# Third mixer branch and output product as split one-pass products, with the last two modulation units moved ahead

## The edit

Branch 1 and the output product are made of split one-pass products. The raw weights stay in ring slots 0 to 2 (branch weights, output weights, `mg5` and modulation units 10 and 11 are kept off the last slot). Their high parts go to the last slot (branch 1 and the second output unit) or to free places of the arena (first output unit), and their low parts are written over the raw weights. The activations are split from PSUM. Units 10 and 11 of the modulation, and their turning, stand after branch 0 and branch 2. The merge of the gates and the turning are done group by group. The store of the keys goes ahead of a wait on the GpSimd queue. The diff, without new semaphores and a counter's base:

```diff
@@ -200,24 +200,25 @@
             u(("br", l, b), ("y", l, b, 1, 1))
 
         branch(0)
+        mod(l, 10)
         p("cvT", l, 0), p("cvT", l, 1)
+        mod_turn(l, 10)
         for i in range(4):
             p("sc", l, 1, i)
         branch(2)
+        mod(l, 11)
         p("attT", l, 0)
+        mod_turn(l, 11)
         for i in range(4):
             p("PT", l, 1, i)
         p("attT", l, 1)
         for g in range(G):
             p("gbc", l, 0, g, 0), p("gbc", l, 0, g, 1)
         branch(1)
-        mod(l, 10)
         p("mT", l, 0, 0), p("mT", l, 0, 1)
-        mod_turn(l, 10)
-        mod(l, 11)
+        p("mix", l, 0, 0)
         p("mT", l, 1, 0), p("mT", l, 1, 1)
-        mod_turn(l, 11)
-        p("mix", l, 0, 0), p("mix", l, 0, 1), p("mix", l, 1, 0)
+        p("mix", l, 0, 1), p("mix", l, 1, 0)
         p("h2T", l, 0, 0), p("h2T", l, 0, 1)
         p("mix", l, 1, 1)
         u(("out", l, 0), ("mix", l, 1, 0)), u(("out", l, 1), ("mix", l, 1, 1))
@@ -271,6 +272,14 @@
 SLOT, NTH, BEFORE = [], [], []
 
 
+def keeps_off_last(name):
+
+    return name[0] in ("br", "out", "mg5") or (name[0] == "mod" and name[2] >= 10)
+
+
+LATE = 3 * 4
+
+
 def done_with(name):
 
     if name[0] in MSPLIT:
@@ -282,7 +291,7 @@
 
 for _i, _u in enumerate(UNITS):
     _in_dense = ("wg", 0) in UNITS[:_i + 1] and ("v", 1) not in UNITS[:_i + 1]
-    _held = [max([_j for _j in range(_i) if SLOT[_j] == _s], default=-1) for _s in range(XRING if _in_dense else RING)]
+    _held = [max([_j for _j in range(_i) if SLOT[_j] == _s], default=-1) for _s in range(XRING if _in_dense or keeps_off_last(_u) else RING)]
     SLOT.append(min(range(len(_held)), key=lambda _s: (done_with(UNITS[_held[_s]]) if _held[_s] >= 0 else -1, _held[_s], _s)))
     _same = [_j for _j in range(_i) if SLOT[_j] == SLOT[_i]]
     NTH.append(len(_same) + 1)
...
@@ -460,7 +469,8 @@
         yd_hi, yd_lo = hT_r[:, 0:D], hT_r[:, D:2 * D]
         z_r = nc.alloc_sbuf_tensor_at("z_r", [P, 256], F32R, offset=nc.lookup_mloc(z).addr)
         ST = z_r[:, 0:256]
-        ring_r = nc.alloc_sbuf_tensor_at("ring_r", [P, W], F32R, offset=nc.lookup_mloc(ring).addr + 4 * 3 * W)
+        ring_r = [nc.alloc_sbuf_tensor_at(f"ring_r{i}", [P, W], F32R, offset=nc.lookup_mloc(ring).addr + 4 * i * W)
+                  for i in range(RING)]
         arena_r = nc.alloc_sbuf_tensor_at("arena_r", [P, 27136], F32R, offset=nc.lookup_mloc(arena).addr)
         hg_hi, hg_lo = arena_r[:, 8192:9216], arena_r[:, 9216:10240]
         eT_hi, eT_lo = arena_r[:, 20992:24576], arena_r[:, 14336:17920]
@@ -469,6 +479,26 @@
         dT_hi, dT_lo = arena_r[:, 6144:6144 + 22 * T], arena_r[:, 6144 + 22 * T:17408]
 
         hm_lo = arena_r[:, 13312:15360]
+        att_hi, att_lo = arena_r[:, 12288:13312], arena_r[:, 18944:19968]
+        m_lo = (arena_r[:, 1024:2048], arena_r[:, 12288:13312])
+
+        def late_unit(l, u):
+
+            return (("br", l, 1), ("out", l, 0), ("out", l, 1))[u]
+
+        def late_raw(l, u, q):
+
+            b = SLOT[UIDX[late_unit(l, u)]] * W + q * PART
+            return slice(b, b + PART)
+
+        def late_part(l, u, q):
+
+            qs = slice(q * PART, (q + 1) * PART)
+            lo = ring_r[SLOT[UIDX[late_unit(l, u)]]][:, qs]
+            if u == 1:
+                b = (10240, 11264, 6144, 25088)[q]
+                return arena_r[:, b:b + PART], lo
+            return ring_r[RING - 1][:, qs], lo
 
         def early_part(j):
 
...
@@ -752,10 +782,10 @@
                                    qarg[:, 256 * n:256 * n + 256].rearrange("p (h v) -> p h v", h=HP))\
                         .then_inc(state_stored, 16)
                 na_loads(l)
+                await_copied(pool, "kbtok", l)
+                pool.dma_start(new_k[0, l].rearrange("t h d -> t (h d)"), kbtok).then_inc(kv_stored, 16)
                 await_product(pool, *(("attT", l, 1) if l else ("oT", l, 1)))
                 load_ln(ln1[l], l, 0)
-                await_copied(pool, "kbtok", l)
-                pool.dma_start(new_k[0, l].rearrange("t h d -> t (h d)"), kbtok).then_inc(kv_stored, 16)
                 if l == DEPTH - 1:
                     load_router()
                 await_product(pool, "h2T", l, 1, 1)
...
@@ -1070,11 +1100,18 @@
                         for n in range(2):
                             tokens_times(("y", l, b, g, n), (lambda k, g=g: src(g, k)), w, ks=4, n0=512 * n)
 
+                def late_part_ready(u, q):
+
+                    pe.wait_ge(late_lo, LATE * l + 4 * u + q + 1)
+                    return late_part(l, u, q)
+
                 copied("oT", l, 0), copied("oT", l, 1)
                 branch(0, lambda g, k: o[:, g * 512 + k * P:g * 512 + (k + 1) * P])
+                mod_unit(l, 10, mrow)
                 for g in range(G):
                     copied("cvtok", l, g)
                     turned(("cvT", l, g), [acc[:, g * 512 + j * P:g * 512 + (j + 1) * P] for j in range(4)])
+                mod_turn(l, 10, mrow)
                 copied("kctxT", l)
                 for i in range(4):
                     o_ = claim("sc", l, 1, i)
@@ -1088,6 +1125,7 @@
 
                 copied("cvT", l, 0), copied("cvT", l, 1)
                 branch(2, lambda g, k: acc[:, g * 512 + k * P:g * 512 + (k + 1) * P])
+                mod_unit(l, 11, mrow)
 
                 def na_values(g):
                     o_ = claim("attT", l, g)
@@ -1105,6 +1143,7 @@
                     full(ins, "attT", l, g)
 
                 na_values(0)
+                mod_turn(l, 11, mrow)
                 pe.wait_ge(P_ready, G * l + 2)
                 for i in range(4):
                     turned(("PT", l, 1, i), [Pm[:, (4 * i + j) * P:(4 * i + j + 1) * P] for j in range(4)])
@@ -1121,20 +1160,30 @@
 
                 gate_rows(0, diag1)
                 copied("attT", l, 0), copied("attT", l, 1)
-                branch(1, lambda g, k: attT[:, g * 512 + k * P:g * 512 + (k + 1) * P])
-                mod_unit(l, 10, mrow)
-
                 for g in range(G):
+                    ys = [(claim("y", l, 1, g, n), slice(512 * n, 512 * n + 512)) for n in range(2)]
+                    for k in range(4):
+                        ks = slice(g * 512 + k * P, g * 512 + (k + 1) * P)
+                        inss = split_mm(ys, att_hi[:, ks], att_lo[:, ks], *late_part_ready(0, k), k == 0, k == 3)
+                    for n in range(2):
+                        full(inss[n], "y", l, 1, g, n)
+
+                def gated_turned(g):
                     pe.wait_ge(m_ready, G * l + g + 1)
                     for h in range(2):
                         turned(("mT", l, g, h), [gates[:, g * 3 * D + (4 * h + j) * P:g * 3 * D + (4 * h + j + 1) * P]
                                                  for j in range(4)])
-                    mod_turn(l, 10 + g, mrow)
-                    if g == 0:
-                        mod_unit(l, 11, mrow)
 
                 def mixed(g, n):
-                    tokens_times(("mix", l, g, n), hTk(g), arrived(("out", l, n)))
+
+                    copied("mT", l, g, 0), copied("mT", l, g, 1)
+                    o_ = claim("mix", l, g, n)
+                    for k in range(KD):
+                        w_hi, w_lo = late_part_ready(1 + n, k // 2)
+                        ins = split_mm([(o_, slice((k % 2) * 512, (k % 2 + 1) * 512))],
+                                       hT_r[:, k * T + g * P:k * T + (g + 1) * P], m_lo[g][:, k * P:(k + 1) * P],
+                                       w_hi, w_lo, k == 0, k == KD - 1)[0]
+                    full(ins, "mix", l, g, n)
 
                 def normed_turned(g):
                     pe.wait_ge(x_ready, 2 * G * l + g + 1)
@@ -1152,10 +1201,10 @@
                     for h in range(2):
                         turned(("htok", g, h), [hTk(g)(4 * h + j) for j in range(4)])
 
-                copied("mT", l, 0, 0), copied("mT", l, 0, 1)
-                mixed(0, 0), mixed(0, 1)
-                copied("mT", l, 1, 0), copied("mT", l, 1, 1)
-                mixed(1, 0)
+                gated_turned(0)
+                mixed(0, 0)
+                gated_turned(1)
+                mixed(0, 1), mixed(1, 0)
                 normed_turned(0)
                 mixed(1, 1)
...
@@ -1570,6 +1619,14 @@
                 for i in range(2):
                     take(PT[:, i * 512:(i + 1) * 512], ("PT", l, 0, i))
                 norm_sqrt(2)
+                mod_rows(l, 10, mrow)
+
+                def late_high(u, q):
+
+                    name = late_unit(l, u)
+                    if q == 0:
+                        sc.wait_ge(w_loaded[SLOT[UIDX[name]]], 16 * NTH[UIDX[name]])
+                    act_(late_part(l, u, q)[0], ring[:, late_raw(l, u, q)], ACT.Copy).then_inc(late_hi, 1)
 
                 for g in range(G):
 
@@ -1579,29 +1636,45 @@
                                    ACT.Silu, scale=vecs[:, 64 * l + 52 + j:64 * l + 53 + j],
                                    bias=vecs[:, 64 * l + 56 + j:64 * l + 57 + j])
                     free(ins, "cvT", l, g)
```

(112 more changed lines are left out.)

## The computation

```python
mod = silu(cond) @ w_mod + b_mod                # 1024 -> 6144: 12 units of 512 columns in the kernel
h = x * (1 + sc1) + sh1
z = h @ w_in                                    # feeds three branches and the gates mg
y_a = (gla(...) * silu(ra)) @ w_br_gla          # 512 -> 1024, branch 0
y_b = attention(...) @ w_br_na                  # 512 -> 1024, branch 1, the third in the kernel's order
y_c = conv_module(...) @ w_br_cv                # 512 -> 1024, branch 2
g = sigmoid(mg)
m = g[:, :, 0] * y_a + g[:, :, 1] * y_b + g[:, :, 2] * y_c
mix = m @ w_out                                 # 1024 -> 1024, the output product
x = layer_norm(alpha * x + g1 * mix)
h = x * (1 + sc2) + sh2
x = layer_norm(alpha * x + g2 * ffn(h))         # layer 0: dense SwiGLU, layer 1: top 2 of 8 experts
```

## Baseline

| | before |
|---|---|
| median of 3 runs | 1948.45 us (1948.41 to 1948.51) |
| profiled execution | 1948.2 us, its span 1946.0 us |
| TensorE matmuls busy | 1867.2 us (96%) |
| VectorE busy | 1461.6 us (75%) |
| ScalarE busy | 1140.7 us (59%) |
| float32 products (L798), share of the chain that ended last | 11% |
| stretch 275 to 345 us, layer 0: PE, DVE, ACT busy; clock; DMA | 67.55, 32.65, 20.32 us; 1.00; 160 GB/s |
| stretch 785 to 870 us, layer 1: PE, DVE, ACT busy; clock; DMA | 82.55, 44.09, 24.79 us; 0.98; 127 GB/s |

### Profiler output for the unedited kernel

The page is one execution under the profiler, slowest core; times in us unless marked ns, Lnnn a source line. Parts: engine busy times, 40 slices in busy tenths (PEclk is TensorE's granted clock), DMA queues, the critical chain, the costliest instruction groups (busy, mean ns, idle before and its releaser), DMA issues.

```text
span 1946.0 us, 25187 instructions
## 1 busy us (share of the span) xinstructions
PE 1867.2 (96%) x9103; PEld 1412.3 (73%) x9103; DVE 1461.6 (75%) x1806; ACT 1140.7 (59%) x1358; POOL 33.6 (2%) x58
## 2 busy tenths in 40 slices
PE   4999999999999999998999999999999999999995
PEld 1786455577868864545788888888888888888884
DVE  1446965554565479645998989989999899898997
ACT  2453223444435523321887878888788788787883
POOL 2000010000000000000000000000000000000000
PEclk9999999999999999998999999999999999999998
DMA  9566543476678354333899999999999999999991
GB/s 350 214 226 217 178 136 131 172 258 218 241 261 290 132 178 152 116 127 127 308 366 350 363 363 340 368 346 358 368 335 360 360 356 368 337 370 346 356 370 75
DMA packets 227186, 529.66 MB, mean 272 GB/s; under 512 B 4968, under 2 KB 7520, under 8 KB 227120
## 3 DMA queue, kind: packets, MB, share of 16 engines
q1 hardware_dynamic: 223136, 518.01, 73.8%
q0 software_dynamic: 3072, 8.78, 1.5%
q10 hardware_dynamic: 912, 1.97, 0.3%
HBM read 526.12 MB, written 2.62 MB: 272 GB/s over the span
## 4 chain that ended last, share of the span: by engine, by line
PE 88%; DVE 8%; ACT 2%; DMA 1%; issue 1%; ACTq 0%; SPq 0%; DVEq 0%
PE ps L868 20%; PE ps L870 20%; PE ps L869 20%; PE ps L798 11%; DVE arena L2007 3%; PE ps L819 2%; PE ps L822 2%; PE ps L821 2%; PE ps L1256 2%; PE ps L832 2%; PE ps L855 2%; PE ps L1277 1%; DMA ring<-in_w_mod 1%; PE ps L1119 1%; DVE arena L1918 0%
## 5 line engine op out<-in xcount | busy, mean ns | idle before, releaser
L2308 DVE TENSOR_TENSOR arena_r<-ring,arena_r 128x1024 fp32r<-128x1024 f32 x672 | 804.3, 1223 | 71.1 <-ACT arena_r L1711 35.6
L1711 ACT ACTIVATE arena_r<-ring 128x1024 fp32r<-128x1024 f32 x672 | 707.5, 1061 | 171.0 <-PE ps L870 161.3
L868 PE MATMUL ps<-arena_r 128*128 128x512 f32 (+1 forms) x1720 | 678.3, 394 | 12.8 <-DVE arena_r L1765 5.3
L869 PE MATMUL ps<-arena_r 128*128 128x512 f32 (+1 forms) x1720 | 669.3, 389 | 0.0
L870 PE MATMUL ps<-arena_r 128*128 128x512 f32 (+1 forms) x1720 | 625.9, 389 | 0.0
L868 PEld LDWEIGHTS ps<-arena_r 128*128 128x128 f32 x1720 | 324.8, 189 | 82.2 <-issue 15.0
L870 PEld LDWEIGHTS ps<-arena_r 128*128 128x128 f32 x1720 | 324.7, 189 | 68.1
L869 PEld LDWEIGHTS ps<-arena_r 128*128 128x128 f32 x1720 | 325.2, 189 | 64.2 <-issue 0.2
L1765 DVE TENSOR_TENSOR arena_r<-ring,arena_r 128x1024 fp32r<-128x1024 f32 (+1 forms) x134 | 158.7, 1193 | 167.5 <-ACT arena_r L1409 166.8
L1409 ACT ACTIVATE arena_r<-ring 128x1024 fp32r<-128x1024 f32 (+1 forms) x134 | 137.6, 1033 | 184.6 <-PE ps L870 132.4
L798 PE MATMUL ps<-ring,hT 128*128 128x512 f32 x512 | 224.1, 594 | 0.0
(11 more groups left out here) (252 smaller groups left out, 1254.2 us busy)
## 6 DMA issues: line engine op xcount, KB each, us to landing
ring<-in_moe_w_gate SPq DMA_DIRECT2D x56, 2048.0 KB, 7.8
ring<-in_moe_w_up SPq DMA_DIRECT2D x56, 2048.0 KB, 8.0
ring<-in_moe_w_down SPq DMA_DIRECT2D x56, 2048.0 KB, 8.7
ring<-in_w_in SPq DMA_DIRECT2D x28, 2048.0 KB, 10.6
ring<-in_w_mod SPq DMA_DIRECT2D x24, 2048.0 KB, 8.1
ring<-in_ffd_w_gate SPq DMA_DIRECT2D x5, 2048.0 KB, 12.8
ring<-in_ffd_w_up SPq DMA_DIRECT2D x5, 2048.0 KB, 7.8
ring<-in_ffd_w_down SPq DMA_DIRECT2D x5, 2048.0 KB, 7.7
```

What stands on the lines that cost most here:

```text
L868: mm(o_, hi, w_hi[:, n], start=start, stop=False)
L869: mm(o_, hi, w_lo[:, n], start=False, stop=False)
L1711: act_(split_part(j)[0], raw_part(j), ACT.Copy).then_inc(part_hi, 1)
L2308: V.tensor_tensor(w_lo, raw_part(j), w_hi.bitcast(F32), ALU.subtract).then_inc(part_lo, 1)
```

## Forecast, written ahead of the run

Where the change acts, TensorE was taken to bound the kernel most of the time. Keeping 4.5 us in layer 0, where VectorE's chain sets the end, and about 7 us in layer 1 gave 11.5 us less: 1937 us, range 1933 to 1943 us.

## Timing with the edit

Run time stayed within half a per cent, down by 0.39%.

| | before | changed |
|---|---|---|
| median, 14 runs each | 1947.85 us (1942.31 to 1948.61) | 1939.62 us (1932.56 to 1943.36) |
| ratio of the times, 95% interval | | 0.9961 (0.9953 to 0.9970), so 7.6 us less (5.8 to 9.2) |
| span of the profiled execution | 1946.0 us | 1938.7 us |
| matmuls busy, VectorE, ScalarE | 1867.2, 1461.6, 1140.7 us | 1854.2, 1494.7, 1160.8 us |
| end of branch 0 to the second load of the dense up weights, layer 0 | 99.2 us | 98.0 us |

What follows compares the result with a forecast made beforehand.

Steps and rivals of the forecast that it cites:

- TensorE is given 17.2 us: Third branch and output product: 48 split products a layer, each 0.18 us cheaper, free 8.6 us a layer, 17.2 in all.
- The price of a pass: In split products, one-pass matmuls were taken to start 0.226 us apart, so a product of three takes 0.68 us.
- The moved units are plain work, 5.4 us a layer: Two modulation units and their turning, ahead of the third branch, no longer fill waits for the merge: 5.4 us a layer.
- The exponential moves to about 310 us, and TensorE waits about 1 us: Second softmax, layer 0: late weights and their split move the exponential from 301.7 us; scores come about 1 us late.
- The third branch ends 3 us later and the second output product 4.5 us earlier; layer 0 keeps 4.5 us: Layer 0: branch ends at 335.8 us, second output product near 350 us; VectorE's chain then moves by the same 4.5 us.
- the stretch between them: Layer 0, third branch's end to second output product: 22 us become 14, with group 0's merge under group 1's products.
- Layer 1 keeps about 7 us: In layer 1 TensorE is the limit through the last output product, so about 7 us are kept.
- The weights land 8 us later and the splits reach the output product late, for 1952 us: Strongest way to a slower kernel: ScalarE holds the exponential for the third branch's late weights; chance of slower 0.03.

## Afterwards

### Why the prediction was right, and where its sum was too large

The forecast was 11.5 us less, and the kernel takes 7.6 us less (ratio 0.9961, interval 0.9953 to 0.9970); the direction and the range held, and a third of the forecast gain did not come.

**The main cause.** The output product starts sooner after the third branch because the merge of group 0 of the gates now runs on VectorE under the products of group 1. With this merge (the sum of the three gated branches) put back behind the third branch, and all else of the change kept, the kernel took 1952.4 us against 1939.62 us: 12.8 us, more than the whole gain. Three steps lead from the kernel before to the change by kernels that ran: the two modulation units moved ahead, alone on the kernel before, brought it to 1958.05 us (about 10 us worse); the split of both products with all that it needs (three ring slots, the high and low parts, the output products begun between the turnings), with the merge still late, to 1952.4 us (5.7 us better); the merge under the products to 1939.62 us (12.8 us better). By the ratios the steps are 9.5 us worse, 4.5 us better and 12.7 us better. They are told in this order, and another order would share them out differently: the early merge without the split was not run.

**"TensorE is given 17.2 us."** Mis-sized by a little. The third branch takes 11.2 us where it took 13.75, and one output product 5.6 us (two of them from 345.1 to 356.3 us) where it took 6.87. That is 2.55 + 4 x 1.27 = 7.6 us a layer, 15.2 us in all, 2.0 us less than forecast. The price of a pass was read off a stage where passes start 0.226 us apart; here they start 0.233 us apart.

**"The moved units are plain work, 5.4 us a layer."** Right in kind: 10.9 us in all were forecast for the two units and their turning, and moved alone on the kernel before they cost about 10 us. Almost nothing came back behind the third branch: 5.4 us of work had gone from there, and the first output product still started 7.7 us after the branch's end in layer 0, where it had started after 8.1 us, because the wait for the merge was bare. What the forecast put at nothing was TensorE's clock. In that kernel the bare wait of 3.37 us goes with a granted clock of 0.78 (338 to 345 us) and 0.69 (345 to 351 us), and the 48 instructions of three output products take 22.19 us instead of 20.77. With the wait filled by matmuls that nobody reads, the clock stayed at 1.00 and the stages of both layers together took 3.8 us less. In the changed kernel TensorE waits only 1.68 us behind the third branch, and its clock stays at 1.00 there. With the merge put back it waits 3.74 and then 1.46 us, the clock is 0.50, and the first output product takes 2.6 us longer in layer 0 and 2.4 us in layer 1, which is why that cost 12.8 us and not the 7.5 us of the waits alone. That the changed kernel escaped this was luck as far as the prediction goes: the same 5 us on top of 1939.6 us would have been outside its range.

**"The exponential moves to about 310 us, and TensorE waits about 1 us."** The mechanism was right and the wait mis-sized: the exponential starts at 309.06 us, which is 310.9 us on the clock of the profile before (the changed profile leads by 1.8 us), and TensorE waits 2.25 us in layer 0. With the exponential put ahead of the split, the wait was gone and the kernel took 1936.53 us. What a split third branch saves (2.5 us a layer) is about what this order costs: with the third branch in plain float32 and the output product split, the kernel took 1937.25 us. So the 5 us for which the third branch was split did not arrive.

**"The third branch ends 3 us later and the second output product 4.5 us earlier; layer 0 keeps 4.5 us."** This is the step that failed. With the 1.8 us taken off by which the changed profile leads when branch 0 ends, the third branch ends 5.3 us later than before, and the second output product (its residual on VectorE at 354.68 us before, 351.01 us after) only 1.9 us earlier. What was forecast for the stretch between them nearly came: from the third branch's end to the second output product 22 us became 14.9 us, and 14 had been forecast. The missing 2.6 us are, estimated from the rows, about 1.1 us of later scores, about 0.7 us from the scores to the branch's first product (their turning and copying; the turning took 2.57 us and not 1.97), and about 0.7 us of slower passes. From there VectorE's chain sets the end of layer 0, as forecast. One more loss was missed: TensorE now idles 2.66 us where it idled 1.95 us before the second group is turned, and the clock, 1.00 in that stretch before, falls to 0.76 from 374 to 380 us, so layer 0 keeps 1.2 us of its 1.9. The row and the window, first of the kernel before, then of the change (the last three figures of a window are the clock, the DMA share and GB/s):

```profile
376.56 1.09 PE L832 MATMUL ps<-cst,x 128*128 128x128 f32 x8 [1.95 <-DVE x L1754]
374.00:380.00 6.00, 4.05 (x17) 2.26 (x16) 3.40 (x9) 4.30 (x8) 0.00 (x0) 1.00 1.05 391
```

```profile
372.88 1.49 PE L862 MATMUL ps<-cst,x 128*128 128x128 f32 x8 [2.66 <-DVE x L1827]
374.00:380.00 6.00, 6.00 (x15) 3.08 (x14) 2.24 (x5) 4.73 (x9) 0.00 (x0) 0.76 0.25 90
```

**"Layer 1 keeps about 7 us."** 5.6 us were kept. TensorE is the limit there through the last output product, as forecast, and the wait for the scores was shorter than in layer 0 (1.13 us). The passes alone, 7.6 us and not 8.6 us saved a layer, are about 1 us of the 1.4 us that are missing; that is an estimate.

**"The weights land 8 us later and the splits reach the output product late, for 1952 us."** This way to the other side did not open: the third branch's weights landed about 1 us later than forecast, and TensorE never waited for the split of the output weights. The kernel with the late merge did take 1952.4 us, for another reason.

### What to carry to other kernels

Before work is moved off a wait, look at what else that wait would cost: here two units filled the wait for a merge, and the merge had to be brought under earlier products for the move to pay. When a cheaper product needs its weights prepared by engines that also serve the path, put the path's own instruction first in their in-order queues (the exponential before the split took 4.6 us off the two stages and 3.1 us off the median), and compare what the cheaper product saves with what its preparation delays: the split of the third branch saved 2.5 us a layer and gave nothing. With fewer ring slots, list which unit each load has to wait for; one such list shows both the late third branch weights and why the move could not be left out.

### What the runs showed of the hardware

- TensorE's clock. After idling 3.74 and then 1.46 us behind the third branch, TensorE was granted 0.50 of full speed, the lower of its two levels (1.2 of 2.4 GHz), from 340 to 346 us, and one-pass matmuls of 512 columns started 0.43 us apart; from 350 to 356 us, with TensorE busy throughout, it was back at 0.98. Shorter waits went either way: in the changed kernel 2.25 us of waiting ahead of the third branch left the clock at 1.00, and 2.66 us, with waits of 0.46 and 0.86 us in the 10 us ahead of it, were followed by 0.76. In a kernel with a bare wait of 3.37 us, four useless float32 matmuls in the wait kept the clock at 1.00 and made the stages of the two layers 3.8 us shorter. The Trainium skill, "TensorE: Matmul & The Clock Gate", section "What's actually happening", says that "the default state is throttled, and activity releases the throttle"; these rows agree.
- The spread. The changed kernel's 14 runs lie between 1932.56 and 1943.36 us. In its profile the 16 float32 products that end at 803 us took 14.65 us at a granted clock of 0.94, while the kernel before took 13.93 us for the same at 1.00. The change doesn't touch them. The whole stretch between the two stages took 431.1 us in the profile before, 433.8 us in that of the change and 429.3 to 432.6 us in the six others, though no edit alters TensorE's work there. So one profile can differ from another by more than some steps of this study, and each step was read from stages and rows as well as from medians.
- A pass of 128x512 starts 0.226 us after the last in the expert stage and 0.233 us in the third branch and the output product, all at a granted clock of 1.00. Why was not tried.
